# The head of a two-layer trunk kernel reordered: small tables, one small chain of operations, some scores and table loads change place, and TensorE gets four extra matmuls

**Profile.** How to read it: one execution, slowest core, us unless ns; L and a number is a source line. 1 busy time by engine, 2 the same in 40 slices (tenths; PEclk the granted TensorE clock), 3 DMA queues, 4 the chain that set the end, 5 groups by cost and what they waited for, 6 DMA issues and landing times.

```text
span 1615.0 us, 15770 instructions
## 1 busy us (share of the span) xinstructions
PE 1384.3 (86%) x4904; PEld 748.0 (46%) x4904; DVE 1065.4 (66%) x2556; ACT 665.8 (41%) x1900; POOL 563.6 (35%) x517
## 2 busy tenths in 40 slices
PE   4839989898879998998887999899888888877776
PEld 2535545444425665564343666656444444422222
DVE  1256766676665777788667677778868574667644
ACT  1214525445344424525534442453554433344333
POOL 0013333444333332334533333233453434344431
PEclk9969999999999999999999999999999998999999
DMA  9159999999999999999999999999999999999996
GB/s 387 73 225 422 423 421 414 423 421 423 422 420 415 425 421 399 380 420 421 421 421 422 421 423 422 400 394 420 391 421 421 422 422 422 421 421 421 422 421 253
DMA packets 85492, 644.25 MB, mean 399 GB/s; under 512 B 9761, under 2 KB 10401, under 8 KB 13729
## 3 DMA queue, kind: packets, MB, share of 16 engines
q0 software_dynamic: 73728, 536.90, 80.3%
q1 hardware_dynamic: 10816, 105.98, 15.8%
q10 hardware_dynamic: 864, 0.37, 0.1%
HBM read 642.17 MB, written 1.05 MB: 398 GB/s over the span
## 4 chain that ended last, share of the span: by engine, by line
PE 45%; DMA 29%; DVE 15%; ACT 8%; issue 2%; ACTq 0%; DVEq 0%
DMA ring<-experts,idx 28%; PE acc L1176 26%; DVE ring L862 7%; PE rbank L1147 5%; PE ab L1090 3%; PE ab L1094 2%; PE y L975 2%; ACT L498 2%; PE ab L964 2%; PE y L1139 1%; ACT diag L397 1%; DMA lbr<-lb_raw 1%; ACT coef L397 1%; PE cbank L1147 1%; PE acc L964 1%
## 5 line engine op out<-in xcount | busy, mean ns | idle before, releaser
L1176 PE MATMUL acc<-ring,diag 128*128 128x512 f32 x2048 | 999.0, 617 | 173.7 <-ACT diag L397 166.1
L387 POOL DMA_INDIRECT ring<-experts,idx x512 | 562.4, 1098 | 1023.9 <-PE acc L1176 893.6
L862 DVE CUSTOM_DVE_ANT_0 ring<-ring,xn 128x1024 f32<-128x1024 f32 x512 | 624.5, 1223 | 304.8 <-DMA ring<-experts,idx 298.5
L1176 PEld LDWEIGHTS acc<-ring,diag 128*128 128x128 f32 x2048 | 366.5, 194 | 614.0 <-ACT diag L397 324.9
L498 ACT ACTIVATE gel<-dots 128x1 f32<-128x1 f32 x512 | 103.4, 202 | 772.3 <-DVE dots L862 771.6
L397 ACT ACTIVATE diag<-ident,coef 128x128 f32<-128x128 f32 x512 | 205.7, 402 | 16.7
L397 ACT ACTIVATE coef<-gate,gel 128x1 f32<-128x1 f32 x512 | 150.9, 295 | 16.7
L1147 PEld LDWEIGHTS rbank<-xTs,wroute 128*128 128x128 f32 x896 | 121.0, 199 | 61.3 <-issue 61.3
L1147 PE MATMUL rbank<-xTs,wroute 128*128 128x128 f32 x896 | 121.8, 283 | 13.2 <-DVE si L749 12.3
L1090 PEld LDWEIGHTS ab<-xTs,wmix 128*128 128x128 f32 x512 | 64.0, 192 | 10.5 <-issue 10.5
L1090 PE MATMUL ab<-xTs,wmix 128*128 128x128 f32 x512 | 67.6, 275 | 0.0
(11 more groups left out here) (183 smaller groups left out, 938.6 us busy)
## 6 DMA issues: line engine op xcount, KB each, us to landing
wroute<-route_w SPq DMA_DIRECT2D x16, 2304.0 KB, 12.8
wmix<-hgrn_in SPq DMA_DIRECT2D x16, 2048.0 KB, 11.9
ring<-experts,idx POOLq DMA_INDIRECT x512, 15.2
wmix<-hgrn_out SPq DMA_DIRECT2D x8, 1024.0 KB, 12.1
ring<-attn_in SPq DMA_DIRECT2D x4, 1536.0 KB, 14.7
wmix<-attn_out SPq DMA_DIRECT2D x6, 1024.0 KB, 25.7
wmix<-attn_in SPq DMA_DIRECT2D x4, 1536.0 KB, 11.8
gain<-gains SPq DMA_DIRECT2D x5, 512.0 KB, 9.0
```

Source lines behind the costliest of these rows:

```text
L387: pool.indirect_dma_start(out=ring[:, k * 2 * D:(k + 1) * 2 * D], out_offset=None, in_=experts, in_offset=bass.IndirectOffsetOnAxis(ap=idx ...
L862: dve.tensor_tensor_reduce(out=u_rows(k), in0=u_rows(k), in1=xn[:, tile], scale=1.0, scalar=0.0, op0=ALU.mult, op1=ALU.add, accum_out=dots ...
L1176: last = nc.tensor.matmul(acc[:, j * HALF:(j + 1) * HALF], diag[:, n % DIAGS], v_rows(k)[:, j * HALF:(j + 1) * HALF], start=n % PER == 0, ...
```

**Starting point.**

- Median of 3 runs: 1617.2 us (1615.57 to 1617.21)
- Profiled execution: its own time: 1617.03 us
- Profiled execution: span in the trace: 1615.0 us
- Busy: TensorE (matmul): 1384.3 us, 86%
- Busy: VectorE / ScalarE / GpSimd: 1065.4 / 665.8 / 563.6 us
- Moved by DMA: 644.25 MB, mean 399 GB/s
- Chain that ended last, by engine: PE 45%, DMA 29%, DVE 15%, ACT 8%
- First gather issued: 108.67 us
- First dot product with a gathered row: 118.78 us

**Reference program.**

```python
def reference(x, mixer_norm, ..., hgrn_lb_raw, ...):
    lb = jnp.cumsum(jax.nn.softmax(hgrn_lb_raw.astype(jnp.float32), axis=0), axis=0)
    lb = lb - lb[0]
    h = x
    for i in range(DEPTH):                       # DEPTH = 2
        xn = rmsnorm(h, mixer_norm[i])
        if i % N_MIXERS == 0:
            h = h + swa_attention(xn, attn_w_in[j], attn_sinks[j], attn_w_out[j])
        else:
            h = h + hgrn2(xn, hgrn_w_in[j], lb[j], hgrn_out_norm[j], hgrn_w_out[j])
        h = h + peer_ffn(rmsnorm(h, ffn_norm[i]), peer_w_q[i], peer_sub_keys[i], peer_u[i], peer_v[i])
    return rmsnorm(h, final_norm)

def swa_attention(xn, w_in, sinks, w_out):
    qkv = xn @ w_in                              # 16 heads of 64, 4 key/value heads
    q, k = apply_rope(q, cos, sin), apply_rope(k, cos, sin)
    scores = einsum(q, k_band) / 8, blocked outside the window of two chunks of 64
    probs = exp(scores - m) / (sum(exp(scores - m)) + exp(sink - m))
    return einsum(probs, v_band) @ w_out

def peer_ffn(xn, w_q, sub_keys, u_tab, v_tab):   # one block of 128 tokens at a time
    s = jnp.einsum('phcd,hckd->phck', xn @ w_q, sub_keys)
    ...                                          # top 16 of each half, then top 16 of their 256 sums
    gates = jax.nn.softmax(cv, axis=-1)
    act = gelu(einsum('pd,phkd->phk', xn, u_tab[expert]))
    return einsum('phk,phkd->pd', gates * act, v_tab[expert])
```

**Change tried.** Seven edits. (1) The transfer of `lb_raw` goes from the early group of tables to the late group, and the chain that makes HGRN2's lower bound from it (one subtraction, `Exp` on ScalarE, four small operations on VectorE) goes from the head into phase 0, steps 90 to 92; ScalarE waits for its end before the first HGRN2 gate. (2) The rope tables `cos` and `sin` go from ScalarE's DMA queue to SyncE's, between `x` and the first gain, with a semaphore of their own. (3) VectorE's wait for the early tables goes from before the copy of `xTs` to after the first rope. (4) ScalarE computes a `Sqrt` of a constant at its start and once more ahead of the last `oT0`. (5) TensorE runs four 128x128x512 matmuls on a zeroed buffer into `rbank` before its first transposes; their result is not used. (6) The scores of PEER head 0 come before the projections of head 1. (7) The rope of group 3 comes before `weigh(1)`.

```diff
@@ -113,6 +113,7 @@
         ms = sb("ms", [P, 1])
         ims = sb("ims", [P, 1])
         rstd = sb("rstd", [P, 1])
+        warm = sb("warm", [P, 2])
 
         idx = sb("idx", [P, TILES, PER], U32)
         gate = sb("gate", [P, TILES, PER])
@@ -188,7 +189,7 @@
         cbank = ps("cbank", [P, HALF])
 
         x0_in, x1_in, ident_sem = sem("x0_in"), sem("x1_in"), sem("ident_sem")
-        early_in, late_in = sem("early_in"), sem("late_in")
+        rope_in, early_in, late_in = sem("rope_in"), sem("early_in"), sem("late_in")
         gain_in = [sem("gain_in0"), sem("gain_in1")]
         wattn0_in = [sem(f"wattn0_in{g}") for g in range(ITERS)]
         wout0_in = [sem(f"wout0_in{g}") for g in range(ITERS)]
@@ -204,7 +205,7 @@
         norm_done = sem("norm_done")
         xT_ps, xT_act, xT_dve = sem("xT_ps"), sem("xT_act"), sem("xT_dve")
         lb_zero, lb_exp, lb_ready = sem("lb_zero"), sem("lb_exp"), sem("lb_ready")
-        cleared = sem("cleared")
+        cleared, warm_ready = sem("cleared"), sem("warm_ready")
         dots_ready, diag_ready, slots_free = sem("dots_ready"), sem("diag_ready"), sem("slots_free")
         a_proj, a_v, a_rope, a_qkT_ps, a_qkT = sem("a_proj"), sem("a_v"), sem("a_rope"), sem("a_qkT_ps"), sem("a_qkT")
         a_score, a_nm, a_exp = sem("a_score"), sem("a_nm"), sem("a_exp")
@@ -219,9 +220,9 @@
         r_proj, r_qT, r_score, r_top = sem("r_proj"), sem("r_qT"), sem("r_score"), sem("r_top")
         r_done, r_gate, g_shift, g_exp = sem("r_done"), sem("r_gate"), sem("g_shift"), sem("g_exp")
 
-        EARLY = ((cos_t[:], cos), (sin_t[:], sin), (amask[:], masks_attn),
-                 (sink_t[:], sinks.to_broadcast([P, 4 * GQ])), (lbr[:], lb_raw))
-        LATE = ((iota16[:], iota_in.to_broadcast([P, TOPK])), (hmask[:], masks_hgrn),
+        ROPE = ((cos_t[:], cos), (sin_t[:], sin))
+        EARLY = ((amask[:], masks_attn), (sink_t[:], sinks.to_broadcast([P, 4 * GQ])))
+        LATE = ((lbr[:], lb_raw), (iota16[:], iota_in.to_broadcast([P, TOPK])), (hmask[:], masks_hgrn),
                 (ogain[:], out_gain.to_broadcast([P, P])))
 
         def win0(g):
@@ -321,6 +322,8 @@
                         load_hgrn_out(*to)
 
             sp.dma_start(h[:, 0], x[0]).then_inc(x0_in, 16)
+            for to, of in ROPE:
+                sp.dma_start(to, of).then_inc(rope_in, 16)
             load_gain(0, 0, 0)
             sp.dma_start(win0(0), attn_in[0]).then_inc(wattn0_in[0], 16)
             sp.dma_start(win0(1), attn_in[1]).then_inc(wattn0_in[1], 16)
@@ -375,6 +378,7 @@
 
         @block.gpsimd
         def _(pool):
+            pool.memset(warm[:], 1.0).then_inc(warm_ready, 1)
             pool.memset(prob, 0.0).then_inc(cleared, 1)
             for n in range(PHASES * PER):
                 tile, q, k = own_tile(n // PER), n % PER, n % RING
@@ -402,6 +406,10 @@
             def norm_sqrt(k):
                 act.wait_ge(ims_ready, k + 1)
                 act.activation(rstd[:], ims[:], ACT.Sqrt).then_inc(rstd_ready, 1)
+
+            def warm_table(k):
+                act.wait_ge(warm_ready, 1)
+                act.activation(warm[:, 1:2], warm[:, 0:1], ACT.Sqrt)
 
             def norm_xT(k, side):
                 act.wait_ge(xT_ps, 2 * k + 1)
@@ -458,6 +466,8 @@
             def hgrn(tile, i, r):
                 n = tile * ITERS + i
                 if r == 14:
+                    if n == 0:
+                        act.wait_ge(lb_ready, 1)
                     act.wait_ge(h_proj, 2 * n + 2)
                     values = VA[:, i] if tile == 0 else hv
                     copy(bands(values, 2), ab[:, :, 256:384])
@@ -515,6 +525,9 @@
                     norm_sqrt(norm_at(p, 0))
                 elif q == 6 and p < 3:
                     norm_xT(norm_at(p, 0), 0)
+                elif q == 91 and p == 0:
+                    act.wait_ge(lb_zero, 1)
+                    act.activation(lbe[:], lbp[:], ACT.Exp).then_inc(lb_exp, 1)
                 for unit in range(2, UNITS):
                     if q == ROUTE_PE[unit] + 8:
                         route_copy(p, unit)
@@ -543,11 +556,10 @@
             act.dma_start(ident[:], ident_in).then_inc(ident_sem, 16)
             for to, of in EARLY:
                 act.dma_start(to, of).then_inc(early_in, 16)
+            warm_table(0)
             act.wait_ge(x0_in, 16)
             norm_squares(0, 0)
             norm_sqrt(0)
-            act.wait_ge(lb_zero, 1)
-            act.activation(lbe[:], lbp[:], ACT.Exp).then_inc(lb_exp, 1)
             norm_xT(0, 0)
             v0(0)
             qk0(0)
@@ -568,6 +580,7 @@
             exp0(3)
             oT0(2)
             pT0(3)
+            warm_table(1)
             oT0(3)
             act.wait_ge(h_ready, 1)
             norm_squares(1, 0)
@@ -873,6 +886,14 @@
                     norm_scale(norm_at(p, 0), tile, 0, (1, 2, 2, 3)[p])
                 elif q == 7 and p < 3:
                     norm_xT(norm_at(p, 0), 0)
+                if p == 0 and q == 90:
+                    dve.tensor_tensor(lbp[:], lbr[:], lbr[:], ALU.subtract).then_inc(lb_zero, 1)
+                elif p == 0 and q == 92:
+                    dve.wait_ge(lb_exp, 1)
+                    link(dve.reciprocal(lbp[:], lbe[:]))
+                    link(dve.tensor_tensor(lbe[:], lbe[:], lbp[:], ALU.mult))
+                    link(dve.tensor_tensor(lb[:], lbe[:], lbe[:], ALU.subtract))
+                    dve.tensor_scalar(one_lb[:], lb[:], -1.0, 1.0, ALU.mult, ALU.add).then_inc(lb_ready, 1)
                 for unit in range(2, UNITS):
                     if q in PAIR_DVE[unit]:
                         route_pair(p * UNITS + unit, PAIR_DVE[unit].index(q))
@@ -903,15 +924,10 @@
 
             norm_ims(0)
             norm_scale(0, 0, 0, 1)
+            norm_xT(0, 0)
+            dve.wait_ge(rope_in, 16 * len(ROPE))
+            rope0(0)
             dve.wait_ge(early_in, 16 * len(EARLY))
-            dve.tensor_tensor(lbp[:], lbr[:], lbr[:], ALU.subtract).then_inc(lb_zero, 1)
-            norm_xT(0, 0)
-            dve.wait_ge(lb_exp, 1)
-            link(dve.reciprocal(lbp[:], lbe[:]))
-            link(dve.tensor_tensor(lbe[:], lbe[:], lbp[:], ALU.mult))
-            link(dve.tensor_tensor(lb[:], lbe[:], lbe[:], ALU.subtract))
-            dve.tensor_scalar(one_lb[:], lb[:], -1.0, 1.0, ALU.mult, ALU.add).then_inc(lb_ready, 1)
-            rope0(0)
             mask0(0)
             rope0(1)
             denominators(0)
@@ -920,8 +936,8 @@
             rope0(2)
             denominators(1)
             mask0(2)
+            rope0(3)
             weigh(1, banks0(1)[2])
-            rope0(3)
             denominators(2)
             mask0(3)
             weigh(2, banks0(2)[2])
@@ -1211,6 +1227,9 @@
                     elif q == ROUTE_SCORE[unit]:
                         route_scores(u)
 
+            pe.wait_ge(cleared, 1)
+            for _ in range(4):
+                nc.tensor.matmul(rbank[:], prob[:, 0:P], prob[:, 0:HALF], start=True, stop=True)
             pe.wait_ge(ident_sem, 16)
             transposes(0, 0, 0)
             transposes(0, 0, 1)
@@ -1253,9 +1272,9 @@
             route_begin(0)
             for c in range(2):
                 route_project(0, c, range(KT))
+            route_scores(0)
             for c in range(2, 4):
                 route_project(1, c, range(KT))
-            route_scores(0)
             route_scores(1)
             for p in range(PHASES):
                 for q in range(PER):
```

**Estimate beforehand.** The prediction took a head of single steps, then full DMA engines from about 120 us, to bound the kernel. Its terms, 11.6 + 2.6 + 0.9 + 3.0 - 0.9 = 17.2 us, gave 1600.0 us, 8 times in 10 between 1596.5 and 1604.5.

**Outcome.** The edit saved 1.1% of the run time.

The kernel after the change takes 1598.82 us (median of 4 runs, 1597.59 to 1599.94), against 1617.2 us: a ratio of 0.9888, 95% interval 0.9871 to 0.9905. The profiled execution took 1599.69 us, with a span of 1597.7 us in the trace against 1615.0.

The account below looks back on a forecast made before the run.

Parts of the forecast that it names:

- The copy of `xTs` is freed from the small tables: Start of the head: the first projection needs only xTs and the first weights, starting at 11.7 instead of 23.3 us, saving 11.6 us.
- The extra matmuls leave TensorE warm: First projection in the head: if extra matmuls done near 7 us keep TensorE warm, its 8.02 us shrink by about 2.6 us.
- The square root's table load leaves the chain: Head: the 1.28 us table load is done early, two small VectorE operations beside it remain, saving 0.9 us.
- Head 1's projections leave the way: Head, before the first indices: 3.57 us of projections leave the way, ScalarE's 0.4 us copy comes back, saving 3.0 us.
- The lower bound's chain costs phase 0 0.9 us: Phase 0, steps 91 and 92: one Exp and two 1.28 us table switches, mostly hidden by queued gathers; 0.9 us allowed.
- The head's saving reaches the end whole: After the head: DMA engines are full and move the same bytes, so gathers start earlier by the whole saving.

**Why the prediction was right, and where it was not.**

The forecast was 1600.0 us, between 1596.5 and 1604.5, by a sum of 17.2 us; measured were 1598.82 us, and 17.15 us in the head. That the sum came out so near was luck, since its errors cancelled: the extra matmuls were put 3.0 us too high, the start of the first projection 0.6 and head 1's projections 0.8 too high; the rope of group 3, worth 3.5 us, was put at nothing, and 0.9 us was taken off for a cost that did not show.

**The main cause** of the gain is the wait at the head's start: 10.97 of the 17.15 us by which the first gather came earlier. Small tables stood on ScalarE's DMA queue while SyncE's queue moved weights of 1 to 1.5 MB each, and VectorE waited for all five before it copied `xTs`. Before the change they landed at 7.3, 11.7, 15.8, 19.5 and 22.3 us, each just behind one transfer of the other queue (gain 7.1, weights 11.05, 15.2, 19.0, 21.6 us): one small table for each large transfer. ScalarE's copy of its half of `xTs` stood behind the `Exp` of the lower bound, which needs the last of these tables, and so it waited as well, to 22.66 us. With the two rope tables alone moved to the front of the other queue, the last table landed at 9.8 us, the first projection started at 12.62 us instead of 23.29, and the kernel took 1609.61 us beside 1616.84. With the lower bound alone moved, the first projection started at 20.26 us and the kernel took 1615.29 us beside 1618.27. The Trainium skill says on its page DMA: Bandwidth & Descriptors, in the section on queues, rings and completion order, that each DMA engine takes turns between the queues it has work for and finishes a whole packet before it switches. The trace agrees: from 11.8 to 15.3 us SyncE's queue moved 131 packets (1.41 MB) and ScalarE's 126 (0.11 MB), so the two took turns by packets, and a table of 64 or 160 KB, with as many packets as a transfer of 1536 KB, took as long.

Point by point:

- *The copy of `xTs` is freed from the small tables, and the first projection starts at 11.7 us, 11.6 us earlier.* Right but for 0.6 us: it started at 12.32, 10.97 us earlier, on the first weights, which landed at 12.2 us. The forecast blamed the wait for `lb_raw` and did not ask why a transfer of 4 KB took 19 us. With `lb_raw` and its whole chain put back into the head, the rope tables kept in their new place and the other edits as in the change, the first projection still started at 11.56 us, and the kernel took 1600.47 us, the same as the change within the intervals. So the move of the lower bound by itself let the first projection start 3.0 us earlier (and the first gather 2.6 us), and it won nothing on top of the tables' new order.
- *The extra matmuls leave TensorE warm, 2.6 us.* Wrong in the profiled execution: the first projection took 8.39 us instead of 8.02. The step that failed was to count matmuls done by 7 us as good for a projection at 12 us. TensorE rested for 3.0 and 1.3 us in between, and the granted clock was 0.50 when it began. With seven matmuls and an eighth in the second rest the clock stayed at 1.00 and the projection took 5.40 us. Without any, the kernel took 1601.51 us (ratio 0.9903 against 0.9888 with four), with eight 1597.82 (0.9879); the intervals of all three overlap, so what the four are worth over many executions stays open. With the four alone the clock can hold too: in the trace of the kernel with the lower bound back in the head the rests were 1.7 and 1.3 us and the projection took 5.40 us. The same four matmuls, begun at 1.78 us each time, took 5.13 us in the trace of the change, 5.65 in that with the lower bound back and 6.13 in that with the rope of group 3 put back, so the clock rose at a different point each time. The Trainium skill's page TensorE: Matmul & The Clock Gate, in Part 1, says that the watch on TensorE's activity runs freely and does not start with the kernel, so that one kernel changes its clock at different points in different runs; these three durations agree.
- *The square root's table load leaves the chain, 0.9 us.* Right: 0.89 us between the add into `h` and the scaled `xn`.
- *Head 1's projections leave the way, 3.0 us.* Right in kind, 2.19 us in size. The term took the clock as given. The 32 records of head 0's projection took 6.70 us instead of 6.04, since they stood at half the clock for longer: about 6.0 us from their start instead of 4.7, an estimate from the windows (0.55 granted from 78 to 80 us, and before the change 0.65 from 92 to 94 us). The scores behind them took 0.73 instead of 0.46 us. Together these are about the difference. In the other kernels this projection took 5.38 to 6.55 us, so its length varied with the execution.
- *The lower bound's chain costs phase 0 0.9 us.* It cost nothing that can be seen. ScalarE's `Exp` had its two table loads of 1.28 us and VectorE waited 1.4 us for it once, until 367 us, but TensorE was busy for all of the 5 us around it (365 to 370), while the DMA engines moved 400 GB/s instead of 424. From the first gather to the end it took 1506.2 us, against 1506.3 before. Since that time differs by up to 3.5 us between kernels for a reason that stays open, a cost of 0.9 us is not excluded.
- *Missing from the sum: the rope of group 3 ahead of `weigh(1)`.* It was not given a term, and the stretch that holds it won 3.48 us. With this swap alone undone the first gather came 3.32 us later and the kernel took 1604.17 us (ratio 0.9913 against 0.9888 with it): 2.4 us in which TensorE waited for the rope, and then an output projection of 6.25 us instead of 3.63, most of it at half the clock, less 1.7 us that came back at other places, mostly from two projections that were shorter in this execution. This error of about 3.5 us low and that of the extra matmuls, about 3 us high, are the two large ones.
- *The head's saving reaches the end whole, since the DMA engines set the pace of the rest.* So it was here, 17.15 us in the head and 17.3 us of span. In the kernels with one edit done or undone up to 3.4 us more were spent behind the first gather (1509.7 us against 1506.3, with the rope tables alone moved), for a reason that stays open, so this step held here but is no rule.

**What to carry to other kernels.**

When an engine waits long for a tiny transfer, look at what the other queues move at that time and at the order of issue; putting the small tables ahead of the large ones in one queue freed the head here, while taking the waiting work away only passed the wait to the next table. In a chain of single steps, ask for each engine what its program has between two steps that another engine waits for in order: five operations in the wrong place cost TensorE a wait of 2.4 us, and the lower clock after it 2.6 us more. And extra matmuls must last until the work that is to be fast begins, or they may give nothing.

**What the runs showed of the hardware.**

- A transfer of 4 KB, the last of six on its queue, took 19.0 us to land beside 1.5 MB transfers of another queue, and 7.7 us with the two rope tables ahead of the weights in that other queue. The two queues took turns by packets, not by bytes. Of the kernel before, from 0 to 22.3 us (packets, MB, share of the 16 engines), SyncE's queue (q1) and ScalarE's (q10):

```profile
q1 hardware_dynamic: 935, 7.69, 84.1%
q10 hardware_dynamic: 864, 0.37, 5.9%
```

  ScalarE's 864 packets are six transfers of 4 to 160 KB, 144 packets for each if they are alike; SyncE's 935 are six transfers of 512 to 1536 KB and a part of the next. With about as many packets in a 4 KB table as in 1536 KB of weights, each further table landed 3.7 to 4.4 us behind the one before it while the weights came in transfers of 1536 KB, and the last one 2.8 us behind, when a transfer was of 1024 KB.
- In these traces the windows give TensorE's granted clock as 1.00 from the start until its first fall. In the kernel before the row says so from 24 to 28.5 us while the records came every 0.64 us, twice the 0.33 us of the later ones: the engine was at 1.2 GHz. At the start of these traces the spacing of the matmuls tells the clock, not the row:

```profile
24.00:28.50 4.50, 4.50 (x8) 2.32 (x7) 0.00 (x0) 0.00 (x0) 0.00 (x0) 1.00 1.02 425
28.50:31.00 2.50, 2.50 (x9) 1.50 (x8) 0.00 (x0) 0.00 (x0) 0.00 (x0) 1.00 1.02 426
```

- A table switch of ScalarE took 1.28 us and the function started 0.01 us behind it:

```profile
365.72 1.28 ACT L530 ACT_TABLE_LOAD   x1
367.01 0.21 ACT L530 ACTIVATE lbe<-lbp 128x8 f32<-128x8 f32 x1
```
